# Output projection in half-bank products: every second pair of tiles by 256 columns

### Which function is being tuned?

```python
    for i in range(DEPTH):                      # DEPTH = 2
        hn = _rmsnorm(h, norm_g[i])
        u = hn @ w_in[i]
        ...
        h = h + jnp.concatenate([ya, yb], axis=-1) @ w_out[i]
        e = _rmsnorm(p[i] @ w_pe[i], pe_g[i])
        h = h + e * jax.nn.sigmoid(h @ w_pg[i])
```

### What does the change do?

In each round the first pair of tiles stays as it is. The second pair is made by a new function, `pair_halves`: each product of 512 columns becomes two of 256, one for each half of the bank, with the same weights and in the same order otherwise. The flag that begins a sum is set on the first half's first product, the one that ends it on the second half's last. The waits stay.

```diff
+            def pair_halves(u, s, half, two):
+
+                pe.wait_ge(wl_ready, u + 2)
+                for k in range(UT):
+                    kt = half * UT + k
+                    first, final = kt == 0, kt == NT - 1
+                    cols = [slice((s + b) * UW + k * P, (s + b) * UW + (k + 1) * P) for b in range(2)]
+                    for w, x, start, stop in ((WH, XH, first, False), (WL, XH, False, False), (WH, XL, False, final)):
+                        for b in range(2):
+                            for m in range(2):
+                                c = slice(m * S // 2, (m + 1) * S // 2)
+                                half_done = pe.matmul(two[b][:, c], w[:, cols[b]], tl(x, kt)[:, c],
+                                                      start=start and m == 0, stop=stop and m == 1)
+                            if k == UT - 1 and x is XL:
+                                half_done.then_inc(w_used, 1)
...
                         pe.wait_ge(tile_out, n0 + (i * 4 + (N_OUT + 2 * h)))
-                        pair_unit(u0 + (i * 8 + (OUT0 + 4 * h)), 0, 0, OUT_BANKS[2 * h:2 * h + 2], x0 + NT if h == 0 else None)
-                        pair_unit(u0 + (i * 8 + (OUT0 + 4 * h + 2)), 2, 1, OUT_BANKS[2 * h:2 * h + 2], x0 + NT if h == 0 else None)
+                        if h == 0:
+                            pair_unit(u0 + (i * 8 + OUT0), 0, 0, OUT_BANKS[0:2], x0 + NT)
+                            pair_unit(u0 + (i * 8 + (OUT0 + 2)), 2, 1, OUT_BANKS[0:2], x0 + NT)
+                        else:
+                            pair_halves(u0 + (i * 8 + (OUT0 + 4)), 0, 0, OUT_BANKS[2:4])
+                            pair_halves(u0 + (i * 8 + (OUT0 + 6)), 2, 1, OUT_BANKS[2:4])
```

### What does the profiler show before the change?

The page is one execution under the profiler, slowest core; times in us unless marked ns, Lnnn a source line. Parts: engine busy times, 40 slices in busy tenths (PEclk is TensorE's granted clock), DMA queues, the critical chain, the costliest instruction groups (busy, mean ns, idle before and its releaser), DMA issues.

```text
span 2549.6 us, 38612 instructions
## 1 busy us (share of the span) xinstructions
PE 2543.0 (100%) x13968; PEld 2092.2 (82%) x13968; DVE 1323.9 (52%) x2230; ACT 981.9 (39%) x1516; POOL 1417.0 (56%) x1812
## 2 busy tenths in 40 slices
PE   9999999999999999999999999999999999999999
PEld 7888888888888888888888888888888888888887
DVE  7877766530062387777664301634654655522622
ACT  6222365532262341223655312634322666323521
POOL 6555545455565555555444455555666767655554
PEclk9999999999999999999999999999999999999999
DMA  7333243242333333223333432333333323422322
GB/s 259 102 99 97 92 127 113 96 154 94 99 105 127 115 118 98 98 99 99 111 113 103 158 99 91 99 132 114 109 99 125 99 99 99 140 94 96 99 92 106
DMA packets 87617, 284.79 MB, mean 112 GB/s; under 512 B 8592, under 2 KB 24720, under 8 KB 84432
## 3 DMA queue, kind: packets, MB, share of 16 engines
q1 hardware_dynamic: 77856, 277.89, 32.8%
q10 hardware_dynamic: 9648, 5.36, 1.0%
HBM read 269.55 MB, written 16.81 MB: 112 GB/s over the span
## 4 chain that ended last, share of the span: by engine, by line
PE 100%; DVE 0%; issue 0%; ACT 0%; DVEq 0%
PE acc L1577 19%; PE acc L1579 19%; PE acc L1578 19%; PE sc L1579 6%; PE sc L1578 6%; PE sc L1577 6%; PE sc L1601 3%; PE sc L1603 3%; PE acc L1607 3%; PE acc L1603 3%; PE sc L1607 3%; PE acc L1601 3%; PE tr L1577 1%; PE tr L1579 1%; PE tr L1578 1%; PE att L1792 1%
## 5 line engine op out<-in xcount | busy, mean ns | idle before, releaser
L525 POOL TENSOR_TENSOR WL<-raw,WH 128x256 fp32r<-128x256 f32 x1792 | 1402.2, 817 | 1101.8 <-ACT WH L554 1101.5
L554 ACT ACTIVATE WH<-raw 128x1024 fp32r<-128x1024 f32 x450 | 471.9, 1057 | 1172.2 <-PE acc L1579 652.6
L1577 PE MATMUL acc<-XH,WH 128*128 128x512 f32 x2128 | 831.0, 390 | 0.0
L1578 PE MATMUL acc<-XL,WH 128*128 128x512 f32 x2128 | 828.4, 389 | 0.0
L1579 PE MATMUL acc<-XH,WL 128*128 128x512 f32 x2128 | 828.0, 389 | 0.0
L1577 PEld LDWEIGHTS acc<-XH,WH 128*128 128x128 f32 x2128 | 399.4, 188 | 87.2 <-issue 4.5
L1579 PEld LDWEIGHTS acc<-XH,WL 128*128 128x128 f32 x2128 | 399.4, 188 | 83.4
L1578 PEld LDWEIGHTS acc<-XL,WH 128*128 128x128 f32 x2128 | 399.4, 188 | 82.4
L1577 PE MATMUL sc<-XH,WH 128*128 128x512 f32 x640 | 249.0, 389 | 0.0
L1578 PE MATMUL sc<-XL,WH 128*128 128x512 f32 x640 | 249.0, 389 | 0.0
L1579 PE MATMUL sc<-XH,WL 128*128 128x512 f32 x640 | 249.0, 389 | 0.0
(11 more groups left out here) (290 smaller groups left out, 2970.1 us busy)
## 6 DMA issues: line engine op xcount, KB each, us to landing
raw<-in_w SPq DMA_DIRECT2D x450, 512.0 KB, 3.5
h_spill<-H SPq DMA_DIRECT2D x8, 1024.0 KB, 6.4
H<-h_spill SPq DMA_DIRECT2D x8, 1024.0 KB, 7.2
a<-bias_band SPq DMA_DIRECT2D x16, 384.0 KB, 3.9
H<-in_x SPq DMA_DIRECT2D x5, 1024.0 KB, 8.7
Y<-v_spill ACTq DMA_DIRECT2D x16, 256.0 KB, 5.7
bias_band<-bias_line SPq DMA_DIRECT2D x1, 3072.0 KB, 15.4
out<-H SPq DMA_DIRECT2D x3, 1024.0 KB, 8.3
```

Source lines behind the costliest of these rows:

```text
L525: part = pool.tensor_tensor(WL[:, c], raw[:, c], WH[:, c].bitcast(F), ALU.subtract)
L554: act.activation(WH[:, c], raw[:, c], ACT.Copy).then_inc(wh_ready, 1)
L1577: pe.matmul(bank, WH[:, c], xh, start=first, stop=False)
L1578: pe.matmul(bank, WH[:, c], xl, start=False, stop=False)
```

### How long did it take before?

| | before |
|---|---|
| time, median of 3 | 2551.93 us (2550.58 to 2551.99) |
| span of the profiled execution | 2549.6 us |
| TensorE matmuls | 2543.0 us busy, 13968 |
| TensorE weight loads | 2092.2 us busy, 13968 |
| VectorE / ScalarE / GpSimd busy | 1323.9 / 981.9 / 1417.0 us |
| granted TensorE clock | 1.000 |

### What did the forecast say?

The prediction took TensorE to bound the kernel: 768 products, each 16 ns dearer as two halves, add 12 us to 2552 us. It forecast 2564 us, between 2551 and 2576, with chance 0.72 of slower by over 0.2%.

### What happened to the run time?

Run time stayed within half a per cent, up by 0.37%.

| | before | after |
|---|---|---|
| time, median of 5 | 2551.19 us (2550.58 to 2551.99) | 2560.65 us (2560.55 to 2561.61) |
| span of the profiled execution | 2549.6 us | 2558.8 us |
| TensorE matmuls and weight loads, each | 13968 | 14736 |

The ratio is 1.0037, 95% interval 1.0025 to 1.0048: slower by 9.5 us, little but clear of the interval. The granted clock is 1.000 in both (the higher level, 2.4 GHz), so the clock has no part in it.

A forecast was written before the change was run, and what follows sets the result against it.

The forecast's parts named there:

- TensorE's own instructions are the chain: Whole span: TensorE is busy throughout and its instructions form the chain of waits, so a product's cost goes straight into the end.
- The rival it named: Second pairs: the load hides wholly behind a half, halves cost nothing, time stays at 2552 us; within 0.2% had chance 0.24.
- The sum's own upper price: Second pairs: a half at 125 ns adds 24 ns for each pair of halves, 18 us in all.
- each half would load its weights anew: Second pairs: each 256-column matmul has a weight load of its own, as the kernel has as many loads as matmuls.
- the reading of the 226 ns: Second pairs: eight 512-column products from 545.62 to 547.43, 226 ns each; as pure streaming, two halves would cost the same.
- its 12 us: Second pairs: 242 against 226 ns for a pair of halves, 16 ns on 768 products.
- can barely hide: Second pairs: a half streaming 113 ns hardly covers its weight load, taken as 110 to 125 ns.
- two load figures: Weight loads beside short matmuls: 125 ns each for eight transposes' loads, 110 ns for the kernel's usual kind.
- the next pair of loads: After the transposes: a load of the usual kind takes 110 ns, 316.98 to 317.09, before its successor starts.
- Its 121 ns for a half: Second pairs: likeliest time of a 256-column matmul, within an estimate of 113 to 125 ns.
- the wrong theory: Second pairs: 226 ns is the streaming of 512 columns; a half would stream in 113 but waits for its longer weight load.

### Why the prediction came out right, by a wrong account

**The direction, the range and the path held.** Forecast were 2564 us, 2551 to 2576; measured are 2560.65. That TensorE's own instructions are the chain, so that a nanosecond more on a product goes straight into the end, was right: 13.3 ns on 768 products is 10.2 us, the changed stretches of the two layers grew by 10.3, and the time rose by 9.5. The rival it named, halves that cost nothing, is excluded by those 9.5 us. The sum's own upper price, 24 ns a product, gave 2570 us; for the rest of the range up to 2576 it has no reason. That each half would load its weights anew, though they were just used, was right too: 768 more loads in the profile.

**The step that failed is the reading of the 226 ns.** The prediction took the 226 ns of a 512-column product for its streaming, so that two halves would stream in the same time, and got its 12 us from a weight load that a half of 113 ns "can barely hide". The runs show something else. With full loads, matmuls of 256, 288, 320 and 512 columns start 120.0, 133.3, 146.3 and 226.7 ns apart. From 256 to 512 columns that is 106.7 ns more, 2.4 columns per ns (the granted clock is 1.000, the upper level, 2.4 GHz), and at every width 13.0 to 13.4 ns are left over. **The main cause of the measured outcome is this fixed cost of about 13 ns for each matmul with its load: a product in one piece pays it once, in two halves twice.** If a matmul only had to wait for its load, 288 and 320 columns, which cover it, would go at the rate of the 512 (226.7 ns), in 127 and 142 ns; they took 133 and 146.

**The load does have a floor, but the halves lie above it.** With 128, 192 and 224 columns the distance is 111.7 ns whatever the width; a product in four quarters then took 447 ns, and the kernel with the first layer's second pairs in quarters and the second layer's in halves 2641 us. A half of 256 columns, at 120 ns, is 8 ns above that floor. The change stops just before the width (about 236 columns, by 111.7 less 13.3 ns at 2.4 per ns) at which the load would begin to set the pace.

**One of the prediction's two load figures was misread as well.** It took eight transposes' loads in 1.00 us for 125 ns each. Between the starts of the first and the second lie 0.23 us, the distance of a 512-column matmul, and one starts with the first, at 315.98 us. Weight loads of the kernel before, the same stretch cut to begin after it:

```profile
316.21 0.79 PEld L1750 LDWEIGHTS tr<-ident,H 128*128 128x128 f32 x7
316.98 0.19 PEld L1577 LDWEIGHTS acc<-XH,WH 128*128 128x128 f32 x1
```

Seven loads in 0.77 us are 110 ns each, the same as the 110 ns that it read from the next pair of loads. Its 121 ns for a half, an estimate between 113 and 125, met 120.0 by luck: the upper end came from this misreading, and with 110 ns on both ends the load would have hidden behind a half of 113 ns and the sum would have been nothing.

**The Trainium skill states the form, with another number.** "TensorE: Matmul & The Clock Gate" of the Trainium skill, section "Back-to-back issue gap", gives the gap of isolated matmuls as their columns at 2.4 per ns and 2.5 ns more; for a stream of loads and matmuls it gives about 81 ns with 128 columns and 131 with 512. This case's traces, a stream with fp32r operands and a load for each matmul, have the form of the first with 13 ns in place of 2.5, and neither figure of the second: 111.7 and 226.7 ns. An estimate with the skill's 2.5 ns has the halves cost the kernel 2 us; measured are 9.5.

**What stays open** is what TensorE does in those 13 ns. It goes with the matmul and its load of 128 columns; it does not go with a bank or with weights used twice in a row (halves that change both each time also take 120.0 ns). With 64 weight columns it is 7 ns beside 256 columns and 17 ns beside 512, so it is not simply a share of the load; there two halves (226.7 ns) even cost less than one piece (230), so the fixed cost is shown for full loads alone. A matmul without a load of its own was not tried, so whether the cost belongs to the matmul or to the load is not shown.

### What carries over to other kernels?

Before cutting a matmul, split its distance from start to start into columns at the granted clock and a rest: the rest is paid once for each piece, so with full loads a product is cheapest in the widest piece that a bank takes, and a piece shorter than its weight load (here below about 236 columns) pays the whole load. One width cannot tell a rate from a fixed cost, and one good total cannot tell two theories apart; three or four widths in one run can. An experiment that shrinks a suspected cost must leave everything else as it is: taking half of the weight columns also changed the shape in which the array is used, and the 113.3 ns of such a half were just what the wrong theory had foretold.

### What was not expected of the hardware?

Fewer weight columns do not make a matmul of 512 columns cheaper: with 64 or 96 of them it took 230 ns, with 128 only 226.7. At 256 columns they do, but not in order: 118, 113, 116 and 120 ns with 32, 64, 96 and 128. The load's own records do get shorter, by 27 ns for 32 columns; weight loads of the kernel with 32, 64 and 96 weight columns (busy us, mean ns of one, idle us before):

```profile
L1623 PEld LDWEIGHTS acc<-XH,WL 128*96 128x96 f32 x192 | 26.6, 161 | 4.4
L1623 PEld LDWEIGHTS acc<-XH,WL 128*32 128x32 f32 x128 | 13.8, 108 | 1.2
L1623 PEld LDWEIGHTS acc<-XH,WL 128*64 128x64 f32 x64 | 8.6, 135 | 6.0
```

That is 0.83 ns a column (161 less 108 ns over 64 columns). The Trainium skill, "TensorE: Matmul & The Clock Gate", section "LDWEIGHTS (loading the stationary operand)", gives the load's time as columns / 1.2 ns, the same slope. An estimate by it is 107 ns for 128 columns; the floor measured here is 111.7.
